# Expert tiles of 32 rows in four column groups, in place of 64 rows in two, in a mixture-of-experts stage on one core

## The chip, the core and the metric

The kernel runs on 1 core of one Trainium2 chip. The metric is the device time of one execution in microseconds. Three runs of the kernel before took 712.14, 713.40 and 714.58 us; their median is 713.4 us.

## What is computed

The reference is one layer of a diffusion backbone on two groups of tokens, 128 context tokens and 256 latent tokens, 384 in all, 1024 wide, in float32. Adaptive norms, a latent attention beside a Fourier mixer, and a merge of the two come first. The change is in what follows, a mixture of 16 experts of which each token takes two:

```python
def hier_moe(h, w_rg, b_rg, w_re, b_re, w_gate, w_up, w_down):
    ...
    combine = jnp.sum(jax.nn.one_hot(expert_idx, N_EXPERTS, dtype=jnp.float32) * e_w[..., None], axis=1)
    a = jnp.einsum('nd,edf->nef', t, w_gate)
    u = jnp.einsum('nd,edf->nef', t, w_up)
    act = jax.nn.silu(a) * u * combine.astype(t.dtype)[..., None]
    y = jnp.einsum('nef,efd->nd', act, w_down)
```

Gate and up of an expert are 1024 x 512 each, down is 512 x 1024: three matrices of 2 MB, 48 of them. The kernel computes only the two experts that a token is routed to, 768 rows in all.

## The kernel before, in words

The front part (to about 409 us) makes the modulations, the attention, the Fourier branch and the router. At its end VectorE holds, for each token, the two slots to which its row goes, and a table `tab` in SBUF: the number of tiles of each expert (entries 0 to 15), the index of its first tile (16 to 31) and two more running sums. A tile is SLOTS = 64 rows of one expert; an expert with n rows has ceil(n / 64) tiles, at least one.

GpSimd scatters the normalised rows of the 384 tokens twice into a DRAM tensor `slots` (L616), where each tile has its own 64 rows. The rows of the very first tile are not read back from there but gathered by a one-hot matmul (L925).

Then the expert stage runs, on all engines at once, each in its own program with a loop over experts: five rounds of three experts (e mod 3 is the slot s of the weights' buffers) and the last one behind it. Tiles are counted from 0 through all experts, and semaphores carry these counts.

- SyncE (L515 to L595) does all transfers. There are three slots of three 2 MB pieces (gate, up, down). `expert` (L567) waits until up of expert e's last tile is done, then issues the rows and gate and up of expert e + 3, then waits for the results of e and stores them (`store`, L551, two transfers per tile), then issues down of e + 3.
- TensorE (L928 to L1001): per tile, `tile` (L938) does gate and up, 2 x 8 x 2 matmuls of 128x64 weights (the rows of the tile, transposed) against 256 columns, two column groups side by side (L947); then `between`, which transposes the rows of the next tile (L932); then the two transposes of the activations (L953), and down, 4 x 2 matmuls of 512 columns (L961). `expert` (L965) reads three table entries into registers (L380, L381, L967), runs the first tile, and branches: over the second and third copies of `tile` if the expert has one tile (the branch is recorded at L990), or into them. A third copy in a loop does tiles 3 and on.
- ScalarE (L1512 to L1553): exp(-gate) (L1519), the copy of the transposed rows (L1515) and of the transposed activations (L1522).
- VectorE (L1313 to L1343): 1 + exp, reciprocal, times gate, times up (L1316 to L1323), then the copy of down's result (L1327), which waits for the store that last used its buffer.

The first tile of each expert has its own result buffer `ye[s]` with a semaphore; later tiles share one.

At the end all results are in `slots`; VectorE sees this at L1349, GpSimd gathers two rows for each token (L622), and ScalarE and VectorE weight and add them (L1354 to L1358).

Of the kernel before, what the change touches and what calls it, by code (L numbers as in the profile page):

```python
# [54 lines left out]
C_RC, C_RS, C_DESC, C_STEP, C_EARLIER, C_IOTA = 1792, 1824, 1856, 1860, 1866, 2122  # L55
NCON = 2186


def constants():
# [6 lines left out]
    t[:, C_STEP:C_STEP + 6] = np.array([-1] + [SLOTS * k for k in range(1, MAX_TILES)])[None, :]  # L66
# [18 lines left out]
    t[:, C_IOTA:C_IOTA + SLOTS] = np.arange(SLOTS)[None, :]  # L85
# [110 lines left out]
def program(nc, a):  # L196
    ctx = ExitStack()
    with ctx:
# [18 lines left out]
        tri, steps6 = con[:, C_TRI:C_TRI + P], con[:, C_STEP:C_STEP + 6]  # L217
        iota = con[:, C_IOTA:C_IOTA + SLOTS]
# [50 lines left out]
        xg = work[:, 0:3072].rearrange("p (s j n) -> p s j n", s=ESLOTS, j=2)  # L269
        xeT = work[:, 3072:3584].rearrange("p (i g s) -> p i g s", i=4, g=2)  # L270
        eg = work[:, 3584:3840]
        tile0 = work[:, 3584:3776].rearrange("p (t n) -> p t n", t=NT)
        actv = work[:, 3840:4096]
        actT = work[:, 4096:4352].rearrange("p (j g s) -> p j g s", j=2, g=2)

        ye = hT[:, :, :].rearrange("p a b -> p (a b)").rearrange("p (s n) -> p s n", n=512)
# [35 lines left out]
        over = rtake(NE * 6, "p (e k) -> p e k", e=NE)  # L312
# [28 lines left out]
        t_g, t_u, t_xeTp, t_xeTs = map(sem, ("t_gate", "t_up", "t_xeT_psum", "t_xeT_sbuf"))  # L341
# [36 lines left out]
        def routed(eng, e):  # L378

            return (eng.value_load(tab[0:1, bass.ds(16 + e, 1)], min_val=0, max_val=ALL_TILES),  # L380
                    eng.value_load(tab[0:1, bass.ds(e, 1)], min_val=1, max_val=MAX_TILES))  # L381

# [3 lines left out]
        def _(sp):  # L386
# [41 lines left out]
            wd = a["w_exp_down"][0].rearrange("e (g p j) n -> p e g (j n)", g=2, p=P)  # L428
# [7 lines left out]
            def load_down(e, s):  # L436
                sp.dma_start(piece(3 * s + 2).rearrange("p (g m) -> p g m", g=2), wd[:, e]).then_inc(d_dn[s], 16)
# [27 lines left out]
            cuts = [parts * q // 4 for q in range(5)]  # L465
            for q, done in enumerate(d_y0 + [d_ymore]):
# [46 lines left out]
            load_gate(2, 2)  # L513

            def rows(t):  # L515
                t = nc.s_assert_within(t, 0, ALL_TILES - 1, skip_runtime_bounds_check_because=
                                       "16 experts' counts, 768 in all, are at most 28 tiles")
                return sp.snap(t * SLOTS)

            def load_tile(row, s, j, done):  # L520

                sp.dma_start(xg[:, s, j, :], slots[bass.ds(row, SLOTS), :].rearrange("s (g n) -> (s g) n", g=2)).then_inc(done, 16)

            def count_only(s, dst):

                sp.dma_start(dst[0:1, :], a["const_table"][0:1, 0:512]).then_inc(d_xg[s], 16)

            def second(first, tiles, s, spare):
                with sp.If(tiles > 1):
                    load_tile(rows(first + 1), s, 1, d_xg[s])  # L530
                with sp.If(tiles < 2):
                    count_only(s, spare)

            def load_rows(row, first, tiles, s):

                load_tile(row, s, 0, d_xg[s])
                second(first, tiles, s, xg[:, s, 1, :])
# [3 lines left out]
            load_up(2, 2)  # L541

            second(*routed(sp, 0), 0, yTt[:, 512:1024])
            first, tiles = routed(sp, 1)
            load_rows(rows(first), first, tiles, 1)
            load_down(2, 2)
            first, tiles = routed(sp, 2)
            load_rows(rows(first), first, tiles, 2)
            count_only(0, yTt[:, 0:512])

            def store(T2, row, buf, done):  # L551

# [1030 lines left out]
```

## Time and profile before

| | |
|---|---|
| median of three runs | 713.4 us |
| the profiled execution | 714.72 us |
| its span | 712.8 us |
| TensorE busy | 606.8 us, 85% |
| VectorE busy | 263.9 us, 37% |
| ScalarE busy | 109.3 us, 15% |
| moved by the DMA queues | 186.84 MB, mean 262 GB/s |
| first gate and up matmul | 414.0 us |
| all results stored | 690.1 us |

All times of the trace are microseconds from the start of the span. PE is TensorE's matmul side and PEld its loading of weights; a name with q (PEldq, SPq) is an engine's sequencer, which runs register, branch and DMA-issuing instructions. An engine's busy time counts only its computing instructions. A busy TensorE is not one at its peak: the duration of one matmul includes its way through the array, so a row's mean is longer than the distance to the next.

### The profile page before, as it was taken

What the parts mean: (1) busy time and instruction counts of PE and PEld (TensorE: products, weight loads), DVE (VectorE), ACT (ScalarE), POOL (GpSimd) and SP (SyncE); (2) the same over time, 40 slices, a digit from 0 to 9 for tenths busy, and PEclk for the clock granted to TensorE, in tenths of its full rate; (3) what the DMA queues carried; (4) which work ended last, traced back from release to release, by engine and by line L of the source; (5) the groups of instructions that cost most, each with busy time, mean ns of one, the idle gap of its engine ahead of it and who ended that gap; (6) DMA issues with size and microseconds to landing.
All of it is one profiled execution on the core that took longest, in us unless ns stands there. A gap on an engine that the chain in (4) does not pass through costs nothing.

```text
span 712.8 us, 9073 instructions
## 1 busy us (share of the span) xinstructions
PE 606.8 (85%) x3069; PEld 334.4 (47%) x3070; DVE 263.9 (37%) x574; ACT 109.3 (15%) x286; POOL 14.4 (2%) x20
## 2 busy tenths in 40 slices
PE   2699998889999999999998477777899999999940
PEld 2145554444555555555445244444464545455510
DVE  2110124685575555523183512222132322323226
ACT  3011123233222222100023010000001010101001
POOL 1000000000000000000000200000000000000011
PEclk9889999999999999999998798999899999999985
DMA  8998177002716251910947689999988999999225
GB/s 321 406 368 317 47 250 311 0 7 112 287 67 254 102 227 41 400 41 20 325 191 305 268 330 389 394 390 424 416 337 320 427 335 427 424 420 423 76 64 221
DMA packets 36460, 186.84 MB, mean 262 GB/s; under 512 B 5746, under 2 KB 6286, under 8 KB 25027
## 3 DMA queue, kind: packets, MB, share of 16 engines
q1 hardware_dynamic: 34690, 180.00, 64.0%
q0 software_dynamic: 1728, 6.29, 2.4%
q8 instruction: 26, 0.43, 0.2%
q14 instruction: 16, 0.12, 0.0%
HBM read 168.27 MB, written 18.01 MB: 261 GB/s over the span
## 4 chain that ended last, share of the span: by engine, by line
PE 45%; issue 40%; DVE 6%; DMA 4%; ACT 2%; DVEq 1%; POOL 1%; SPq 1%; POOLq 0%; ACTq 0%
PE bank L812 11%; PE bank L881 6%; DMA big<-in_w_mod 3%; PE bank L675 3%; PE bank L677 3%; PE bank L866 3%; PE bank L868 3%; PE bank L645 3%; PE bank L784 2%; PE bank L834 2%; PE bank L676 2%; PE bank L709 1%; PE bank L758 1%; PE bank L822 1%; DVEq L1009 1%
## 5 line engine op out<-in xcount | busy, mean ns | idle before, releaser
L947 PE MATMUL bank<-big,work 128*64 128x256 f32 x1280 | 152.0, 399 | 21.2 <-issue 21.2
L947 PEld LDWEIGHTS bank<-big,work 128*64 128x64 f32 x1280 | 101.9, 144 | 76.7 <-issue 39.5
L812 PE MATMUL bank<-hT,big 128*128 128x384 f32 x256 | 87.0, 488 | 1.7 <-ACT big L1448 1.7
L961 PE MATMUL bank<-big,work 128*64 128x512 f32 x320 | 73.1, 598 | 12.8 <-ACT work L1522 12.8
L812 PEld LDWEIGHTS bank<-hT,big 128*128 128x128 f32 x256 | 47.8, 190 | 36.1 <-ACT big L1448 3.6
L1327 DVE COPY hT<-bank 128x512 f32<-128x512 f32 x20 | 13.8, 692 | 98.3 <-PE bank L961 98.3
L961 PEld LDWEIGHTS bank<-big,work 128*64 128x64 f32 x320 | 22.2, 137 | 50.8 <-issue 38.5
L881 PE MATMUL bank<-big 128*128 128x512 f32 x96 | 41.4, 592 | 0.0
L1160 DVE RECIPROCAL big<-big 128x384 f32<-128x384 f32 x16 | 40.8, 2553 | 1.2
L1316 DVE TENSOR_SCALAR work<-work 128x256 f32<-128x256 f32 x20 | 5.9, 295 | 94.6 <-ACT work L1519 94.6
L1318 DVE RECIPROCAL work<-work 128x256 f32<-128x256 f32 x20 | 35.1, 1753 | 1.7 <-issue 0.4
L1519 ACT ACTIVATE work<-bank 128x256 f32<-128x256 f32 x20 | 7.7, 384 | 173.2 <-PE bank L947 173.2
L881 PEld LDWEIGHTS bank<-big 128*128 128x128 f32 x96 | 18.3, 190 | 22.7 <-issue 22.2
L645 PE MATMUL bank<-big 128*32 128x512 f32 x192 | 24.8, 645 | 4.6 <-DMA big<-in_w_mod 4.6
L675 PE MATMUL bank<-big,hT 128*128 128x512 f32 x48 | 26.3, 632 | 2.1 <-DVE hT L1054 2.1
L1137 DVE TENSOR_REDUCE small<-bank 128x1 f32<-128x384 f32 (+1 forms) x24 | 11.2, 466 | 39.4 <-PE bank L784 39.2
L677 PE MATMUL bank<-big,hT 128*128 128x512 f32 x48 | 25.4, 612 | 0.0
L1515 ACT ACTIVATE work<-bank 128x512 f32<-128x512 f32 x20 | 11.9, 597 | 70.5 <-PE bank L932 70.5
L866 PE MATMUL bank<-big 128*128 128x384 f32 x64 | 22.1, 488 | 0.7 <-DVE big L1164 0.7
L1463 ACT ACTIVATE big<-bank,small 128x384 f32<-128x384 f32 (+1 forms) x24 | 12.2, 509 | 47.6 <-DVE small L1139 47.6
L1063 DVE TENSOR_SCALAR small<-small 128x2 f32<-128x2 f32 x3 | 0.5, 170 | 50.7 <-ACT small L1368 50.7
L784 PE MATMUL bank<-big 96*128 96x384 f32 (+1 forms) x48 | 18.2, 463 | 1.2 <-ACT big L1426 1.2
(199 smaller groups left out, 585.0 us busy)
## 6 DMA issues: line engine op xcount, KB each, us to landing
big<-in_w_exp_gate SPq DMA_DIRECT2D x16, 2048.0 KB, 12.3
big<-in_w_exp_up SPq DMA_DIRECT2D x16, 2048.0 KB, 15.5
big<-in_w_exp_down SPq DMA_DIRECT2D x16, 2048.0 KB, 16.0
big<-in_w_mod SPq DMA_DIRECT2D x12, 2048.0 KB, 12.0
big<-in_w_in SPq DMA_DIRECT2D x4, 2048.0 KB, 15.9
slots<-yTt SPq DMA_DIRECT2D x3, 2048.0 KB, 20.8
slots<-hT SPq DMA_DIRECT2D x40, 128.0 KB, 12.0
work<-slots SPq DMA_DIRECT2D x19, 256.0 KB
```

What stands on the lines that cost most here:

```text
L645: i = mm(bank[32 * g:32 * g + 32, :], (c32_late if j else c32)[:, k, :], rpiece((f"mod{j}", q), 2048)[:, k % 2, 512 * g:512 * g + 512], st ...
L675: mm(B[b][:, :], lhs, w[:, 0:512], start=(k == 0), stop=(k == KC - 1))
L677: i = mm(B[7 if t == 0 else b + 2][:, :], lhs, w[:, 800:1312], start=(k == 0), stop=(k == KC - 1))
L784: mm(B[1 + u % 2][:, 0:kn], qT[0:QKH, h, t * P:(t + 1) * P], kT[0:QKH, h, k0:k0 + kn], start=True, stop=True).then_inc(*PE.mark(f"S {u}"))
L812: i = mm(bank[:, 0:NTOK], w[:, k, c0:c0 + P], hT[:, k, :], start=(k == 0), stop=(k == KC - 1))
L866: mm(B[1 + c % 2][:, 0:NTOK], wa[:, k, c * P:(c + 1) * P], oT[:, k, :], start=(k == 0), stop=(k == 3))
L868: i = mm(B[3 + c % 2][:, 0:NTOK], (wf_a[:, k, :] if k < 3 else wf_b)[:, c * P:(c + 1) * P], yT[:, k, :], start=(k == 0), stop=(k == 3))
L881: i = mm(B[OB[t][half]][:, :], uT[:, k, t * P:(t + 1) * P], w, start=(k == 0), stop=(k == KC - 1))
L947: i = mm(B[4 * w][SLOTS * g:SLOTS * (g + 1), 0:256], xeT[:, k % 4, k // 4, :], wgu[:, w, k, g * 256:(g + 1) * 256], start=(k == 0), stop=( ...
L961: i = mm(B[1][SLOTS * g:SLOTS * (g + 1), :], actT[:, f % 2, f // 2, :], wdn[:, f, g * 512:(g + 1) * 512], start=(f == 0), stop=(f == 3))
L1160: nc.vector.reciprocal(gates[:, c, :], gates[:, c, :])
L1318: nc.vector.reciprocal(eg, eg)
```

## The change

SLOTS becomes 32, so a tile has 32 rows. With CG = P // SLOTS = 4, each matmul of the stage takes a quarter of its columns in one of four column groups. Gate and up are computed together in one bank: group g reads, of every 512 columns of gate and of up, the columns g, g + 4, g + 8 and so on. Row f of down then belongs to group f mod 4, so that down's rows 4p to 4p + 3, 16 KB in one piece, go to partition p. Rows move to and from `slots` in 1 KB parts, four per row.

The order on TensorE becomes: gate and up of the next tile, the transposes of the rows behind it, down of the tile before, the transpose of the next tile's activations. The first tile of an expert is begun at the end of the expert before. `expert` has five gate-and-up blocks (three copies, one in a loop, one for the next expert) in place of three. Stores move from SyncE to ScalarE, four per tile. SyncE refills a slot when gate and up of the last tile of an expert are done. Up and down of expert 2 are issued at "logT 2" in place of behind the scatter. The first two tiles' rows are fetched or gathered in a pair.

```diff
-SLOTS = 64
+SLOTS = 32
 MAX_TILES = NTOK // SLOTS
 ALL_TILES = NE + 2 * NTOK // SLOTS
+CG = P // SLOTS
+PAIRS = 2
...
-            wd = a["w_exp_down"][0].rearrange("e (g p j) n -> p e g (j n)", g=2, p=P)
+            wd = a["w_exp_down"][0].rearrange("e (p g) n -> p e (g n)", g=CG)
...
-            cuts = [parts * q // 4 for q in range(5)]
-            for q, done in enumerate(d_y0 + [d_ymore]):
+            cuts = [parts * q // (ESLOTS + CG) for q in range(ESLOTS + CG + 1)]
+            for q, done in enumerate(d_y0 + CG * [d_ymore]):
...
+            sp.wait_ge(*PE.at("logT 2"))
+            load_up(2, 2)
+            load_down(2, 2)
...
             def expert(e, s):
                 first, tiles = routed(sp, e)
                 next_first, next_tiles = routed(sp, e + ESLOTS)
-                next_row, last = rows(next_first), sp.snap(first + tiles)
-
-                def refill():
-
-                    load_rows(next_row, next_first, next_tiles, s)
-                    load_gate(e + ESLOTS, s)
-                    load_up(e + ESLOTS, s)
-
-                with sp.If(tiles < 3):
-                    sp.wait_ge(t_u, last)
-                    refill()
-                results(e, s, first, tiles)
-                with sp.If(tiles > 2):
-                    refill()
+                long_expert(s, first, tiles)
+                sp.wait_ge(t_gu, sp.snap(first + tiles))
+                load_rows(next_first, next_tiles, s)
+                load_gate(e + ESLOTS, s)
+                load_up(e + ESLOTS, s)
+                sp.wait_ge(t_y, sp.snap(first + tiles))
                 load_down(e + ESLOTS, s)
...
             def rows_T(s, j, rows_in):
 
                 pe.wait_ge(*rows_in)
-                for q in range(4):
+                for q in range(2):
                     i = tr(B[2][:, q * P:(q + 1) * P], xg[:, s, j, q * P:(q + 1) * P], ident)
                 i.then_inc(t_xeTp, 1)
...
-            def tile(T1, s, weights_in, between):
+            def gate_up(T1, s, arrived_gu):
                 wgu = big[:, 3 * s * PIECE:(3 * s + 2) * PIECE].rearrange("p (w k n) -> p w k n", w=2, k=KC)
+
+                pe.wait_ge(t_xeTs, T1)
+                pe.wait_ge(d_gu[s], arrived_gu)
+                for k in range(KC):
+                    for g in range(CG):
+                        i = mm(B[0][SLOTS * g:SLOTS * (g + 1), 0:256], xeT[:, k % 2, k // 2, :], wgu[:, :, k, g:512:CG],
+                               start=(k == 0), stop=(k == KC - 1))
+                i.then_inc(t_gu, 1)
+
+            def down(T1, s, arrived_dn):
                 wdn = piece(3 * s + 2).rearrange("p (k n) -> p k n", n=D)
...
+                pe.wait_ge(t_aTs, T1)
+                pe.wait_ge(d_dn[s], arrived_dn)
+                pe.wait_ge(t_ye, T1)
+                for f in range(CG):
+                    for g in range(CG):
+                        i = mm(B[1][SLOTS * g:SLOTS * (g + 1), 0:256], actT[:, f, :], wdn[:, f, g * 256:(g + 1) * 256],
+                               start=(f == 0), stop=(f == CG - 1))
+                i.then_inc(t_y, 1)
+
+            def act_T(T1):
+
                 pe.wait_ge(t_act, T1)
...
+                tr(B[3][:, 0:P], actv, ident).then_inc(t_aTp, 1)
...
             def expert(e, s, n, last=False):
+
                 first, tiles = routed(pe, e)
                 more = pe.value_load(tab[0:1, bass.ds(33 + e, 1)], min_val=0, max_val=ALL_TILES)
...
+                def tile(m, next_rows):
+
+                    gate_up(pe.snap(first + (m + 1)), s, gu)
+                    next_rows()
+                    down(pe.snap(first + m), s, dn)
+                    act_T(pe.snap(first + (m + 1)))
...
                 with pe.If(tiles > 1):
-                    tile(pe.snap(first + 2), s, (n_gu, n_dn), after_second)
+                    tile(1, lambda: rows_after(2))
                     with pe.If(tiles > 2):
-                        with pe.Fori(2, tiles) as j:
-                            rows_T(s, 1, (d_xmore, pe.snap((more + j) * 16 - 16)))
-                            tile(pe.snap(first + j + 1), s, (n_gu, n_dn), lambda: None)
-                        next_expert()
-
+                        tile(2, lambda: rows_after(3))
+                        with pe.If(tiles > 3):
+                            tile(3, rows_after_pairs)
+                            with pe.If(tiles > 4):
+                                with pe.Fori(4, tiles) as j:
+                                    rows_T(s, 3, (d_xmore, pe.snap((more + j) * 16 - 48)))
+                                    tile(j, lambda: None)
+                                next_expert()
+                if last:
+                    down(pe.snap(first + tiles), s, dn)
+                    return
+                tiles1 = pe.value_load(tab[0:1, bass.ds(e + 1, 1)], min_val=1, max_val=MAX_TILES)
+                T1 = pe.snap(first + tiles + 1)
+                gate_up(T1, s1, times(n1, 32))
+                with pe.If(tiles1 > 1):
+                    rows_T(s1, 1, (d_xg[s1], times(n1, 32)))
+                with pe.If(tiles1 < 2):
+                    rows_T(s2, 0, (d_xg[s2], times(n2, 32)))
+                down(pe.snap(first + tiles), s, dn)
+                act_T(T1)
...
-            def tile(T1, buf, stored):
+            def gated(T1):
 
                 v.wait_ge(t_exp, T1)
                 ts(eg, eg, 1.0, None, ALU.add)
                 order()
                 nc.vector.reciprocal(eg, eg)
                 order()
...
+                tt(eg, eg, B[0][:, 0:P], ALU.mult)
+                order()
+                tt(actv, eg, B[0][:, P:2 * P], ALU.mult).then_inc(t_act, 1)
+
+            def result(T1, buf, stored):
+
                 v.wait_ge(*stored)
                 v.wait_ge(t_y, T1)
-                cp(ye[:, buf, :], B[1][:, :]).then_inc(t_ye, 1)
...
+                cp(ye[:, buf, :], B[1][:, 0:256]).then_inc(t_ye, 1)
...
+            def store(t, buf, done):
+
+                act.wait_ge(t_ye, act.snap(t + 2))
+                row = tile_row(act, t)
+                for g in range(CG):
+                    act.dma_start(slots[bass.ds(row, SLOTS), g * 256:(g + 1) * 256], ye[SLOTS * g:SLOTS * (g + 1), buf, :]).then_inc(done, 16)
```

On VectorE and ScalarE the loop over experts has the same new shape: the work on the next tile, then the result or the store of the tile before.

## Rows read from the trace of the kernel before

**Rows 1.** The page: the span, and TensorE's busy time

```profile
span 712.8 us, 9073 instructions
...
PE 606.8 (85%) x3069; PEld 334.4 (47%) x3070; DVE 263.9 (37%) x574; ACT 109.3 (15%) x286; POOL 14.4 (2%) x20
```

**Rows 2.** Windows of the expert stage: busy time by engine, granted clock, DMA share, GB/s

```profile
410.00:530.00 120.00, 93.48 (x619) 53.26 (x620) 25.56 (x39) 9.38 (x22) 0.77 (x1) 0.90 0.98 393
530.00:590.00 60.00, 56.87 (x427) 31.97 (x424) 17.88 (x25) 6.28 (x15) 0.00 (x0) 1.00 0.89 345
590.00:660.00 70.00, 66.28 (x502) 38.31 (x500) 20.84 (x30) 7.53 (x18) 0.00 (x0) 1.00 1.01 423
```

**Rows 3.** Timeline of one tile: start, duration, engine, line, idle before

```profile
540.44 7.08 PE L947 MATMUL bank<-big,work 128*64 128x256 f32 x64
...
544.11 0.39 ACT L1519 ACTIVATE work<-bank 128x256 f32<-128x256 f32 x1 [7.21 <-PE bank L947]
...
547.56 0.42 DVE L1323 TENSOR_TENSOR work<-work,bank 128x256 f32<-128x256 f32 x1 [0.42 <-PE bank L947]
...
548.04 0.44 PE L953 MATMUL bank<-con,work 128*128 128x128 f32 x2
...
549.07 3.65 PE L961 MATMUL bank<-big,work 128*64 128x512 f32 x16 [0.59 <-ACT work L1522]
...
552.55 1.25 PE L947 MATMUL bank<-big,work 128*64 128x256 f32 x10
```

**Rows 4.** TensorE's branch at L990, in five windows: duration min/median/max, first and last

```profile
L990 PEldq COMPARE_BRANCH  x1: 5416/5416/5416, 425.1 to 425.1; - x1
...
L990 PEldq COMPARE_BRANCH  x1: 4633/4633/4633, 444.5 to 444.5; - x1
...
L990 PEldq COMPARE_BRANCH  x1: 6105/6105/6105, 474.7 to 474.7; - x1
...
L990 PEldq COMPARE_BRANCH  x1: 5055/5055/5055, 493.5 to 493.5; - x1
...
L990 PEldq COMPARE_BRANCH  x11: 65/213/330, 512.6 to 670.6; - x11
```

**Rows 5.** TensorE's timeline: gate and up behind four idle times

```profile
414.00 8.81 PE L947 MATMUL bank<-big,work 128*64 128x256 f32 x64 [3.91 <-issue]
...
451.69 8.81 PE L947 MATMUL bank<-big,work 128*64 128x256 f32 x64 [3.63 <-issue]
...
483.39 8.49 PE L947 MATMUL bank<-big,work 128*64 128x256 f32 x64 [5.16 <-issue]
...
501.15 9.84 PE L947 MATMUL bank<-big,work 128*64 128x256 f32 x64 [4.06 <-issue]
```

**Rows 6.** The page's group of L645, matmuls in four column groups

```profile
L645 PE MATMUL bank<-big 128*32 128x512 f32 x192 | 24.8, 645 | 4.6 <-DMA big<-in_w_mod 4.6
```

**Rows 7.** Timeline at the stage's end: the last store, and what waited for it

```profile
687.18 1.14 SPq L555 DMA_DIRECT2D slots<-hT  x2
690.13 0.17 DVE L1349 COPY small<-small 128x3 f32<-128x3 f32 x1 [3.13 <-DMA slots<-hT]
```

**Rows 8.** TensorE's register loads at one expert, and all of one line

```profile
L381 PEldq TENSOR_LOAD <-tab x1: 303/303/303, 550.3 to 550.3; - x1
...
L967 PEldq TENSOR_LOAD <-tab x1: 303/303/303, 551.1 to 551.1; - x1
...
L967 PEldq TENSOR_LOAD <-tab x16: 297/306/856, 412.6 to 660.6; - x16
```

**Rows 9.** VectorE's instructions by line: L1202, L1215 (steps of 32 bytes), L1320, L1323 (8 bytes)

```profile
L1202 DVE TENSOR_TENSOR big<-x_sb,big x6: 683/689/692, 359.7 to 379.7; 128x512 f32<-128x512 f32 x6
...
L1215 DVE SCALAR_TENSOR_TENSOR hT<-big,small x6: 1132/1143/1155, 362.8 to 384.1; 128x512 f32<-128x512 f32 x6
...
L1320 DVE TENSOR_TENSOR work<-work,bank x20: 420/422/422, 422.0 to 680.3; 128x256 f32<-128x256 f32 x20
...
L1323 DVE TENSOR_TENSOR work<-work,bank x20: 420/422/423, 422.9 to 681.1; 128x256 f32<-128x256 f32 x20
```

More of the change, by code:

```diff
@@ L381, in routed, with tile_row @@
                     eng.value_load(tab[0:1, bass.ds(e, 1)], min_val=1, max_val=MAX_TILES))
+        def tile_row(eng, t):
+            t = nc.s_assert_within(t, 0, ALL_TILES - 1, skip_runtime_bounds_check_because=
+                                   "16 experts' counts, 768 in all, are at most 40 tiles")
+            return eng.snap(t * SLOTS)
         block = ctx.enter_context(nc.Block())
@@ L513, in _ @@
             load_gate(2, 2)
[L515 to L522, printed above, removed]
+            sp.wait_ge(*PE.at("logT 2"))
@@ L545, in _ @@
[L545 to L548, printed above, removed]
[L549 to L565 removed]
+            load_rows(*routed(sp, 1), 1)
@@ L989, in expert, with rows_after @@
-                tile(pe.snap(first + 1), s, (n_gu, n_dn), after_first)
+                    rows_T(s1, 0, (d_xg[s1], times(n1, 32)))
+                def tile(m, next_rows):
[3 more added lines that the diff above has]
+                    act_T(pe.snap(first + (m + 1)))
+                def rows_after(m):
+                    with pe.If(tiles > m):
+                        rows_T(s, m, rows_in)
+                    with pe.If(tiles < m + 1):
+                        next_expert()
@@ L1540, in expert, with tile @@
+            def expert(e, s, last=False):
+                first, tiles = routed(act, e)
+                def tile(T1):
+                    gate_exp(T1)
+                    rows_T(act.snap(T1 + 1))
+                    act_T(T1)
                 with act.If(tiles > 1):
-                    tile(act.snap(first + 2), after_second)
+                    tile(act.snap(first + 2))
+                    store(first, s, d_y0[s])
                     with act.If(tiles > 2):
                         with act.Fori(2, tiles) as j:
-                            rows_T(act.snap(first + j + 1))
-                            tile(act.snap(first + j + 1), lambda: None)
-                        if not last:
-                            rows_T(act.snap(first + tiles + 1))
@@ L1549, in _ @@
-            rows_T(1, gathered=True)
+                            tile(act.snap(first + j + 1))
+                            store(first + j - 1, ESLOTS, d_ymore)
+                if not last:
+                    tile(act.snap(first + tiles + 1))
+                with act.If(tiles < 2):
+                    store(first, s, d_y0[s])
+                with act.If(tiles > 1):
+                    store(first + tiles - 1, ESLOTS, d_ymore)
+            rows_T(1, gathered=True)
+            gate_exp(1)
@@ L1550, in _ @@
+            tiles0 = act.value_load(tab[0:1, 0:1], min_val=1, max_val=MAX_TILES)
+            with act.If(tiles0 > 1):
+                rows_T(2, gathered=True)
+            with act.If(tiles0 < 2):
+                rows_T(2)
+            act_T(1)
             with act.Fori(0, NE // ESLOTS) as g:
                 for s in range(ESLOTS):
[L1552 to L1553 removed]
+                    expert(g * ESLOTS + s, s)
@@ L1555, in _ @@
+            expert(NE - 1, (NE - 1) % ESLOTS, last=True)
             for t in range(NT):
```

208 lines of the change are left out of this document (94 added, 114 removed).

## The prediction

> **What bounds the kernel now.** Three views, in this order. The page gives a span of 712.8 us with TensorE busy for 607 [rows 1]; the profiled execution took 714.72 us, 1.9 above its span and 1.3 above the median of the three runs. The windows of the expert stage show TensorE busy for 93 of 120, 57 of 60 and 66 of 70 us, while the queues of the weights move 393, 345 and 423 GB/s [rows 2]: two limits lie close together. The timeline of one tile of 64 rows [rows 3] shows 12.1 us from one start to the next (540.44 to 552.55): gate and up 7.08, then the chain of ScalarE and VectorE, then down 3.65. Twenty such tiles are 242 of the stage's 276 us (414.0 to 690.1). The rest is in four places where TensorE waits for a branch of its own sequencer [rows 4] and starts cold afterwards [rows 5]. Nothing that the change touches ahead of 409 us is late now, so all of the sum is made from the stage's start.
>
> **How many tiles.** The reference's router, run on its own inputs, sends 33, 12, 5, 22, 35, 52, 87, 36, 81, 46, 42, 27, 55, 37, 114 and 84 rows to the sixteen experts. In 64s that is 20 tiles, and 20 the trace has; in 32s it is 33: by expert 2 1 1 1 2 2 3 2 3 2 2 1 2 2 4 3, so four experts with one tile, eight with two, three with three and one with four.
>
> **A tile's own work.** Four column groups run side by side: at L645 a 128*32 matmul of 512 columns takes 645 ns, and 192 of them keep TensorE busy for only 24.8 us together [rows 6]. So gate and up of a tile are 16 steps in place of 32, half of 7.08: 3.54 us. This holds if a step of four elements between columns costs nothing (below). Down halves to 1.8. The chain from the last column to the transposes of the activations is 3.45 us now, from 544.11 to the end of L1323; at 128 columns its width-dependent part of 2.6 halves, so 2.15, with 0.35 for the starts: 2.5. Down of the tile before and the next rows' two transposes (2.0 together) now lie beside it and are hidden; if the chain were shorter they would be the path. With 0.2 for the transposes and hand-overs a tile costs 3.54 + 2.5 + 0.2 = 6.24, and 33 tiles 205.9 us. VectorE's copies, now 256 wide, and ScalarE's four store issues (about 0.57 each, from 1.14 for two [rows 7]) fit beside the next gate and up, 2.3 against 3.5: nothing. On SP, stores no longer stand ahead of the loads, and it waits for nothing new: nothing. A store now lands on another queue; its bound from below is the 1.8 us of an idle queue at the end [rows 7], and up to 12 behind weights would cost some 2 x 6 at experts with several tiles: I take nothing, and keep 12 for the range. Up and down of expert 2 are issued some 20 us earlier, which only helps a queue that isn't the bound. The zero fill of the slots shrinks and is cut in seven, the table of tile counts grows by 96 columns (0.1 us twice), and the one-hot gather has the same columns in quarters: nothing, as they precede a start that still waits for the loads.
>
> **What the new order uncovers.** At each expert TensorE's sequencer loads three numbers from the table, 0.76 us apart (550.3, 551.1 [rows 8]). Now they run beside down, whose 32 instructions are already queued: they cost nothing. In the new order what stands ahead of them is act_T, one transpose behind a wait; the loads begin when the chain is done, and gate and up stands behind them. Where nothing was queued the trace has this case: gate and up of the first tile starts at 414.00 behind an idle time of 3.91 [rows 5], with the three loads in it. So 16 x 2.3 = 36.5 us, 15 times one more load and a branch (0.97) = 14.6, and 2.0 for the first ones (856 against 306 ns [rows 8]): 53.1 us.
>
> **Code.** A matmul in float32 is two LDWEIGHTS and two MATMUL (1280 for 20 tiles of 32 calls). The loop over experts holds three copies of a tile per expert, about 1,700 instructions in all; the new one holds five gate-and-up blocks and five downs per expert, (5 x 128 + 5 x 64 + 50 + 50) x 3 = 3,200. An expert of one tile skips some 800 instructions, one of two 600, one of three 400. The trace prices a skip in code not yet at hand: 5.42, 4.63, 6.11 and 5.06 us, mean 5.30, against 0.21 at hand [rows 4]; they fall in the first two rounds, the eleven branches after 512 us take 0.33 at most. The old loop thus stays at hand from the third round on. Whether one twice as long does, no row shows: between 6 skips (two rounds alone) and 15 (each expert but the one with four tiles), and I take 15, since the old one needed two rounds to settle and the new skips reach further. 15 x 5.1 = 76.5 us, all on the path, as the skip stands between act_T and gate and up.
>
> The Trainium skill, "Runtime: NRT & Kernel Launch", Instruction fetch mechanics, says that TensorE's instruction memory is a FIFO of 128 KiB or 2048 instructions in blocks of 256, and that a taken branch outside it waits for a fetch. By that rule the old loop fits and the new one doesn't: 807 us, where a memory that held both would give 744. The trace agrees as far as the old loop goes.
>
> **Clock.** After idle times of 3.6 to 5.2 us gate and up took 8.81, 8.81, 8.49 and 9.84 in place of 7.08 [rows 5], on average 1.9 more: the granted clock is 0.90 over that stretch and 1.00 later [rows 2], so part of it ran at 1.2 of 2.4 GHz. Behind each skip and at the first tile: 16 x 1.9 = 30.4.
>
> **Sum.** The first gate and up can start at 411.3 in place of 414.0 (one load in place of three). 411.3 + 205.9 + 53.1 + 76.5 + 30.4 + 1.8 (the last down) = 779.0; a copy 0.5, four issues 2.3, the landing 1.8: 783.6. From there to the end it is 22.7 as now (690.13 to 712.8). Span 806.3, execution 808.2, less 1.3 for the median: 807 us. The weights aren't the bound then: 39 pieces of 2.1 MB and 9 MB of rows at 423 GB/s [rows 2] are 215 us, against 368.
>
> **Rivals.**
> 1. Strided reads. Gate and up's moving operand now steps 16 bytes. No row shows TensorE doing so. On VectorE a step of 8 bytes is free (L1323 422 ns, L1320 422), and one of 32 bytes takes 1143 ns where 689 do for the same width [rows 9]: 1.66 times. Bounds for TensorE: 1.0 and 2.0, a gain excluded. In the sum I take 1.0, because a column of float32 is wanted only every 0.83 ns there (3.54 us over 16 steps of 256). At 1.66 the tiles cost 77 more: 884. At 2.0 they cost 117 more and the slow clock is hidden: 893. I put it at 890.
> The Trainium skill, "SBUF — State Buffer", Door 1: The DMA port swizzle, speaks of lines of 16 bytes that want two hits each for full bandwidth; by that gate and up would be slower here, a rule against this change.
> 2. Settled code. If the loop stays at hand after two rounds, nine skips fall away with their cold starts, 9 x 7.0 = 63: 744. For it: the old loop settled. Against: twice the length.
> 3. No skip costs at all, or hardly one: 105 less, but idle times of 3.4 us still cool the clock (3.63 did [rows 5]), some 10: 712, no change. Against it: four of six skips in the first two rounds now cost.
> 4. Faster. If the sequencer runs ahead of act_T's wait, loads and skips hide beside the chain as they now hide under down. Its place is the wait for the activations; it decides once TensorE needs less for an expert (2.06 x 6.24 = 12.9) than the weights do (215 / 13 = 16.5). Then the last weights land near 639, up of expert 14 20 us earlier, and seven tiles follow, 44 us: 663, + 5 + 22.7 + 0.6: 691. Against it: the 3.91 us at the first tile, which loads that had run ahead would not have cost.
>
> **Chances.** Forecast 0.45, rival 1 0.28, rival 2 0.12, rival 3 0.08, rival 4 0.07. Differences under 0.3% (2.1 us) can't be told from none. Rival 3 is split: faster 0.10, same 0.03, slower 0.87. The range goes from rival 2 with 2 us of play, 742, to rival 1 with a few late stores, 897; rivals 3 and 4 (0.15) stay outside.
>
> **What would show it.** TensorE's branches of over 4 us: some 15 if right, through to the end of the loop; six or none under rivals 2 and 3; and transfers of the instruction queue all along. MATMULs of gate and up, 128*32 by 256: a tile's group of 64 a pass near 3.5 us warm; near 6 to 7 under rival 1. Idle time ahead of gate and up by "issue" of 3.4 us at an expert with one tile, without a skip's; none under rival 4. The weights' queue below 350 GB/s over the stage. A span under 730 would prove me wrong on the skips, one over 850 on the strided reads.

## The result, and the profile after

The changed kernel takes 950.6 us, median of four runs (949.58 to 951.77), against 713.2 for the kernel before: 1.333 times as long, 95% interval 1.330 to 1.336. The forecast was 807, in a range of 742 to 897. The direction was right; the time lies above the whole range. The kernel before runs in two states, which took 695 to 704 and 707 to 716 us in the sessions of the experiments, and its four executions here, like the profiled one, lie in the slower: against the faster the ratio would be some 1.36 (an estimate, 950.6 over 700).

The page of the changed kernel, which answers to [rows 1]: the span, TensorE's busy time, the queue that brings TensorE's instructions, the chain of waits.

```profile
span 947.8 us, 12996 instructions
...
PE 693.4 (73%) x4654; PEld 323.7 (34%) x4655; DVE 263.9 (28%) x639; ACT 115.1 (12%) x326; POOL 14.5 (2%) x20
...
q8 instruction: 75, 1.23, 0.5%
...
issue 56%; PE 33%; DVE 4%; DMA 3%; ACT 1%; DVEq 1%; POOL 1%; SPq 0%; POOLq 0%; ACTq 0%
```

Two terms are to be seen at once: "issue", time in which TensorE waited for nothing that the profile records as work, and 75 fetches of 16 KB of instructions where the kernel before had 26 (its page: `q8 instruction: 26, 0.43, 0.2%`). The groups by line between 405 and 925 us give the size of both: gate and up (L941) is busy for 246.8 us and sits idle ahead of itself for 173.3.

```profile
L941 PE MATMUL bank<-big,work 128*32 128x256 f32 x2112 | 246.8, 633 | 173.3 <-issue 172.1 <-ACT work L1558 1.2
...
L953 PE MATMUL bank<-big,work 128*32 128x256 f32 x1056 | 65.1, 388 | 3.3 <-issue 3.3
```

Windows of the expert stage, as in [rows 2]; the last three columns are the granted clock, the DMA share and GB/s. The queues move 185 to 250 GB/s, where the kernel before moved 345 to 423: TensorE no longer waits for weights in this stage.

```profile
410.00:530.00 120.00, 64.32 (x625) 24.53 (x617) 14.77 (x34) 6.58 (x21) 0.00 (x0) 0.78 0.65 250
530.00:600.00 70.00, 45.63 (x448) 17.46 (x452) 8.63 (x20) 3.76 (x12) 0.00 (x0) 0.81 0.48 185
```

The timeline of one tile, as in [rows 3], at an expert with two tiles:

```profile
547.20 7.44 PE L941 MATMUL bank<-big,work 128*32 128x256 f32 x64 [2.26 <-issue]
554.57 0.44 PE L928 MATMUL bank<-con,work 128*128 128x128 f32 x2
...
554.94 1.93 PE L953 MATMUL bank<-big,work 128*32 128x256 f32 x32
...
557.03 0.33 PE L960 MATMUL bank<-con,work 128*128 128x128 f32 x1 [0.16 <-DVE work L1349]
...
562.90 0.66 PE L941 MATMUL bank<-big,work 128*32 128x256 f32 x4 [5.54 <-issue]
```

Half the work of an old tile, yet gate and up takes 7.44 us, more than the 7.08 of [rows 3]. The chain behind it, from 554.64 to 557.36, is 2.72. All 33 tiles are like this one: 7.43 to 7.60 and 2.71 to 2.75, right behind a long idle time too. What differs is the idle time ahead, 2.2 us where only loads stand in it, and up to 18.82. TensorE's branches over the tiles that an expert doesn't have (L994, L996, L998) and back to the loop's head (L1025), as in [rows 4]: duration minimum, median, maximum, then first and last.

```profile
L994 PEldq COMPARE_BRANCH  x16: 68/77/6975, 418.0 to 894.0; - x16
L996 PEldq COMPARE_BRANCH  x12: 68/5550/7085, 428.3 to 904.2; - x12
L998 PEldq COMPARE_BRANCH  x4: 67/4983/7079, 604.3 to 914.4; - x4
L1025 PEldq COMPARE_BRANCH  x5: 67/5137/5776, 485.4 to 891.9; - x5
```

Nineteen of them take 3.4 us or more, 113 us together, from 428 to 914 us: all through the loop. The stage then adds up: start 405.7, 33 x 7.46 = 246, 33 x 2.73 = 90, 172 idle, 6.6 from the last transpose to the end of the last down (a slow branch of 3.4 in it), 921; 26.5 from there to the end.

### The profile page after: what moved, and what is told of

It is laid out like the page before. It is cut to its first block, busy times and chain, and to the rows that moved or that the text cites. A ratio compares the mean times of both kernels' runs of the same rounds, so it can differ in the third digit from the quotient of the medians.

```text
span 947.8 us, 12996 instructions
## 1 busy us (share of the span) xinstructions
PE 693.4 (73%) x4654; PEld 323.7 (34%) x4655; DVE 263.9 (28%) x639; ACT 115.1 (12%) x326; POOL 14.5 (2%) x20
## 4 chain that ended last, share of the span: by engine, by line
issue 56%; PE 33%; DVE 4%; DMA 3%; ACT 1%; DVEq 1%; POOL 1%; SPq 0%; POOLq 0%; ACTq 0%
PE bank L806 8%; PE bank L875 4%; DMA big<-in_w_mod 2%; PE bank L669 2%; PE bank L860 2%; PE bank L671 2%; PE bank L862 2%; PE bank L639 2%; PE bank L778 2%; PE bank L828 2%; PE bank L670 1%; PE bank L703 1%; PE bank L752 1%; PE bank L816 1%; DVEq L1036 1%
## 5 line engine op out<-in xcount | busy, mean ns | idle before, releaser
L941 PE MATMUL bank<-big,work 128*32 128x256 f32 x2112 | 246.8, 633 | 173.3 <-issue 172.1
L941 PEld LDWEIGHTS bank<-big,work 128*32 128x32 f32 x2112 | 84.0, 135 | 310.8 <-issue 309.4
L1343 DVE TENSOR_SCALAR work<-work 128x128 f32<-128x128 f32 x33 | 7.5, 228 | 420.4 <-ACT work L1563 420.4
L953 PE MATMUL bank<-big,work 128*32 128x256 f32 x1056 | 65.1, 388 | 3.3 <-issue 3.3
L1563 ACT ACTIVATE work<-bank 128x128 f32<-128x128 f32 x33 | 9.2, 278 | 411.5 <-PE bank L941 411.5
L953 PEld LDWEIGHTS bank<-big,work 128*32 128x32 f32 x1056 | 31.7, 111 | 26.1 <-issue 9.5
L1345 DVE RECIPROCAL work<-work 128x128 f32<-128x128 f32 x33 | 31.4, 953 | 2.4
L1355 DVE COPY hT<-bank 128x256 f32<-128x256 f32 x33 | 14.0, 424 | 16.9 <-issue 10.0
L928 PEld LDWEIGHTS bank<-con,work 128*128 128x128 f32 x68 | 6.9, 141 | 30.8 <-issue 29.3
L828 PE MATMUL bank<-big,work 128*64 128x128 f32 x112 | 17.2, 283 | 0.0
```

Of the source, the lines that this page charges most:

```text
L828: i = mm(o, vv[:, s, h * VH:(h + 1) * VH], pT[:, u % 2, n * P:(n + 1) * P], start=(n == 0), stop=(n == len(slots) - 1))
L941: i = mm(B[0][SLOTS * g:SLOTS * (g + 1), 0:256], xeT[:, k % 2, k // 2, :], wgu[:, :, k, g:512:CG], start=(k == 0), stop=(k == KC - 1))
L953: i = mm(B[1][SLOTS * g:SLOTS * (g + 1), 0:256], actT[:, f, :], wdn[:, f, g * 256:(g + 1) * 256], start=(f == 0), stop=(f == CG - 1))
L1345: nc.vector.reciprocal(eg, eg)
```

## The experiments

They ran later, on three chips, each beside the kernel before, and each ratio is to executions of it that took 695 to 704 us. On this basis the changed kernel would stand near 1.36, so its 1.333 can't be set beside these ratios without an error of some 0.025; the microseconds can be set beside 950.6. The expectations up to e7 were written against 1.333 and 713 us.

| run | median, us | ratio | 95% interval |
|---|---|---|---|
| e1_contig | 875.7 | 1.254 | 1.249 to 1.260 |
| e2_step8 | 878.1 | 1.257 | 1.251 to 1.263 |
| e3_before_step16 | 842.1 | 1.205 | 1.200 to 1.211 |
| e4_short | 845.0 | 1.209 | 1.205 to 1.214 |
| e5_loads | 910.0 | 1.300 | 1.293 to 1.307 |
| e6_step8_short | 750.9 | 1.072 | 1.064 to 1.080 |
| e7_step8_short_loads | 709.6 | 1.017 | 1.011 to 1.022 |
| e8_contig_short_loads | 710.3 | 1.016 | 1.012 to 1.020 |
| e9_two_loads | 707.5 | 1.013 | 1.010 to 1.017 |
| e12_silu | 703.0 | 1.006 | 1.003 to 1.008 |
| e16_before_silu | 697.9 | 0.998 | 0.995 to 1.002 |
| e10_pad384 | 911.9 | 1.305 | 1.300 to 1.311 |
| e11_pad960 | 909.6 | 1.303 | 1.297 to 1.310 |
| e13_pad256 | 907.7 | 1.296 | 1.288 to 1.304 |
| e14_pad384_moved | 893.7 | 1.278 | 1.271 to 1.286 |
| e17_pad256_moved | 847.8 | 1.211 | 1.205 to 1.218 |
| e15_before_moved | 787.9 | 1.125 | 1.119 to 1.131 |
| e18_before_moved256 | 699.1 | 0.999 | 0.996 to 1.002 |

### The step between columns

**e1_contig** undoes the step alone, and gives down's rows the order that belongs to it:

```diff
-wgu[:, :, k, g:512:CG]
+wgu[:, :, k, g * P:(g + 1) * P]
-wd = a["w_exp_down"][0].rearrange("e (p g) n -> p e (g n)", g=CG)
+wd = a["w_exp_down"][0].rearrange("e (g p) n -> p e g n", g=CG)
```

> The changed kernel with one thing undone: each column group of gate and up reads 128 neighbouring columns in place of every fourth one (down's weights then come in four pieces of 4 KB per partition). Theory (a step of 16 bytes between columns is what makes a tile's gate and up 7.46 us): 64 MATMULs back at 3.5 to 3.9 us where TensorE is warm, about 5.5 behind a skip, since the slow clock would show again there; 33 x 3.7 saved, some 18 x 1.9 given back: 850 to 865 us. Rival (four column groups with two segments of 128 columns are slow by themselves, whatever the step): gate and up stays at 7.46 and the time at 950.

Gate and up of a tile falls to 3.66 us where TensorE is warm. Here two tiles, the second behind a slow branch:

```profile
574.22 3.66 PE L941 MATMUL bank<-big,work 128*32 128x256 f32 x64
...
588.02 4.93 PE L941 MATMUL bank<-big,work 128*32 128x256 f32 x64 [7.42 <-issue]
```

The group of L941 is busy for 170.1 us in place of 246.8, and 33 x 3.66 would be 121: the clock takes 49 of it, more than the 34 expected, since 26 of the 33 tiles, not only those behind a skip, run at 4.9 to 6.4 us. So the time, 875.7 us, lies 11 above the range of the theory. The windows show it, a granted clock of 0.72 and 0.76 between the two levels of 1.2 and 2.4 GHz, against 0.90 and 1.00 in [rows 2]:

```profile
L941 PE MATMUL bank<-big,work 128*32 128x256 f32 x2112 | 170.1, 491 | 170.4 <-issue 169.3 <-ACT work L1558 1.2
...
405.00:530.00 125.00, 65.78 (x798) 32.81 (x790) 18.15 (x48) 8.61 (x28) 3.81 (x4) 0.72 0.77 297
530.00:700.00 170.00, 100.72 (x1287) 52.30 (x1287) 28.31 (x66) 12.01 (x39) 0.00 (x0) 0.76 0.60 221
```

**e2_step8** reads every second column of one half:

```diff
-wgu[:, :, k, g:512:CG]
+wgu[:, :, k, g // 2 * 256 + g % 2:g // 2 * 256 + 256:2]
```

> The changed kernel with a step of 8 bytes (every second column of one half) in place of 16; down's weights in two pieces of 8 KB. If what counts is that two columns of one group share a line of 16 bytes, gate and up is as fast as with neighbouring columns and the time that of e1_contig within 3 us. If any step costs, 7.46 us stays and the time is 950; if the cost grows with the distance, gate and up lies near 5.5 and the time near 900.

3.82 to 3.94 us warm, 5% over neighbouring columns, and 878.1 us, within 3 us of e1_contig as the first theory said. A step of 8 bytes is nearly free and one of 16 halves the rate.

**e3_before_step16** puts the step into the kernel before, two column groups, 64 rows:

```diff
-wgu[:, w, k, g * 256:(g + 1) * 256]
+wgu[:, w, k, :].rearrange("p (q j g) -> p g j q", j=2, g=2)[:, g]
```

> The kernel before, tiles of 64 rows in two column groups, with only the step of 16 bytes (and the down weights in one piece of 16 KB that belongs to it). If the step halves the rate of every column group, gate and up of a tile goes from 7.08 to about 14 us: 20 x 7 = 140 more, 850 us. If the limit is one that the column groups share, two of them with a step read no more per ns than they are allowed, gate and up stays near 7.1 and the time at 713. The pieces of 16 KB by themselves: nothing, under either theory.

```profile
597.35 14.60 PE L947 MATMUL bank<-big,work 128*64 128x256 f32 x64
```

14.60 against the 7.08 of [rows 3], 2.06 times. So it is the rate of each column group that halves, with two groups as with four (7.46 against 3.66, 2.04 times), and not a limit that they share; and the run is 142 us longer than the kernel before, against 140 from the step alone in the first theory, so the piece of 16 KB per partition brings next to nothing. The Trainium skill, "SBUF — State Buffer", Door 1: The DMA port swizzle, has lines of 16 bytes that want two hits each; steps of 4, 8 and 16 bytes at 3.66, 3.85 and 7.46 us agree with it.

### The length of TensorE's loop, and where it stands

**e4_short** keeps the step and puts the tiles after an expert's first into one runtime loop:

```diff
 with pe.If(tiles > 1):
-    tile(1, lambda: rows_after(2))
-    with pe.If(tiles > 2):
-        tile(2, lambda: rows_after(3))
...
+    with pe.Fori(1, tiles) as j:
+        gate_up(pe.snap(first + j + 1), s, gu)
...
+        down(pe.snap(first + j), s, dn)
+        act_T(pe.snap(first + j + 1))
```

> The changed kernel, step of 16 bytes and all, with TensorE's tiles after an expert's first in one runtime loop in place of four copies: the loop over experts has some 1,500 TensorE instructions in place of 3,200. Theory (a loop of that length stays at hand after it was run once, a longer one never does): branches over 4 us fall from 17 to 6 or fewer, none after the second round, and the loads behind a jump back no longer stall; 172 us of idle time ahead of gate and up become some 85: 860 to 870 us. Rival (each far taken branch costs 6 us, whatever the length): as many of them as there are, time 945 to 955.

No branch over 0.5 us is left in the stage, and 65.5 us idle time in place of 173.3; the time, 845.0 us, is better than the 860 to 870 of the theory:

```profile
L941 PE MATMUL bank<-big,work 128*32 128x256 f32 x2112 | 248.1, 633 | 65.5 <-issue 64.3 <-ACT work L1549 1.2
```

So the short loop takes away 108 us of the 173. Slow code was more than that, some 125 (below): the runtime loop has registers and a branch of its own, 1.1 us ahead of each of its 17 tiles, which the four copies had not. That it is the length was the theory for **e10_pad384** and **e11_pad960**, which add instructions that are never run to e4_short:

```diff
+if s == 0 and not last:
+    with pe.If(tiles > MAX_TILES - 1):
+        for _ in range(96):   # 240 in e11_pad960, 64 in e13_pad256
+            mm(B[5][0:SLOTS, 0:256], xeT[:, 0, 0, :], piece(0)[:, 0:256], start=True, stop=True)
```

> e4_short with 384 TensorE instructions that are never run, in one place of the loop over experts, jumped over once a round: a loop of some 1,880. Theory (the length of the loop decides, 1,863 of the kernel before settled after two rounds): branches over 3 us in the first two rounds at most, four or fewer, ratio 1.21 to 1.24. Rival (what decides is how far a branch jumps): the pad's branch misses in each of the five rounds, 1.24 to 1.25.

> The same with 960 such instructions, a loop of some 2,450. Theory (a loop over 2,048 is never at hand as a whole): slow branches in every round, the pad's, the one back to the loop's head and some of the skips of experts with few tiles, 10 or more in all, and loads that stall behind a jump: 60 to 100 us, ratio 1.29 to 1.35. Rival (distance alone): the pad's branch once a round, five of 5 to 7 us: 1.25.

Both cost the same, with 12 and 10 slow branches. The expectation of e10_pad384 fell: its loop should have settled as that of the kernel before does. (Its text has 1,880 and 1,863 instructions for the two; the built programs have 1,822 and 1,726.) **e13_pad256** made it shorter than those, 1,694, and **e14_pad384_moved** and **e15_before_moved** left the length alone and put 32 such matmuls, never run, ahead of the loop. These four ask whether length or place counts.

> e4_short with 256 never-run TensorE instructions in the loop: 1,694 in all, under the 1,726 of the kernel before. Length theory (a loop up to about 1,726 to 1,822 settles, a longer one doesn't): slow branches in the first two rounds at most, ratio 1.21 to 1.24. Rival (the pad itself is what can't be jumped over, whatever the loop's length: a jump over more than one block of fetched code): its branch is slow in each round, and the one back to the head too, ratio near 1.30 as with 384.

> e10_pad384 with 128 never-run TensorE instructions ahead of the loop, which moves the loop's head by 131 places. Length theory: as e10_pad384, ratio 1.30 to 1.31, with other branches slow. Position theory (what counts is how many blocks of 256 the loop lies in, and with the head moved it is another number): the branch back to the head settles or, if it was at hand nowhere, still more branches are slow: a ratio under 1.27 or over 1.33.

> The kernel before with its loop's head 134 places later. Length theory: 1,726 settle wherever they stand: four to six slow branches in the first two rounds, ratio 1.00 to 1.01 (one load and a branch more ahead of the loop). Position theory: slow branches in every round, ten or more, ratio 1.06 to 1.10.

e13_pad256 has nine slow branches, as its rival said, though its loop is shorter than the one before. e14_pad384_moved has nine in place of twelve and lies between its two theories. And the kernel before itself, its loop 134 places later and nothing in the loop touched, is 12.5% slower: twelve slow branches, 77 us, where [rows 4] had four. The branches of e15_before_moved, over tiles and back to the head:

```profile
L990 PEldq COMPARE_BRANCH  x16: 65/2654/6889, 427.2 to 750.2; - x16
...
L1002 PEldq COMPARE_BRANCH  x5: 67/7437/7952, 465.3 to 738.6; - x5
```

One rule fits all the placements run so far: a loop stays at hand when it touches at most seven blocks of 256 instructions. The places are counted in the built programs (a matmul in float32 is four instructions, a transpose two, a conditional branch two, anything else one), and the blocks from a start that is fitted: in this count any start from 21 to 50 places ahead of the program's first instruction fits all runs of this document, and the last column takes 24. With six or eight blocks of 256 no start fits.

| run | loop's first place | instructions in the loop | at hand after two rounds | blocks |
|---|---|---|---|---|
| kernel before | 2,797 | 1,726 | yes | 7 |
| e4_short | 3,013 | 1,435 | yes | 7 |
| e15_before_moved | 2,931 | 1,726 | no | 8 |
| e13_pad256 | 3,013 | 1,694 | no | 8 |
| e10_pad384 | 3,013 | 1,822 | no | 8 |
| e14_pad384_moved | 3,144 | 1,822 | no | 8 |
| e11_pad960 | 3,013 | 2,398 | no | 11 |
| changed kernel | 3,013 | 3,233 | no | 14 |
| e17_pad256_moved | 3,120 | 1,694 | yes | 7 |
| e18_before_moved256 | 3,051 | 1,726 | yes | 7 |

The rule was found after the first eight, so the last two had to bear it out: the same two loops, moved so that they touch seven again.

> e13_pad256, the same loop of 1,694 instructions with the same pad, its head 107 places later. Rule of blocks (the loop now lies in seven blocks of 256 and not in eight): no slow branch from the third round on, nine before become two or three, none back to the head; ratio 1.21 to 1.23 where e13_pad256 had 1.296. Rivals (the length, or the pad itself, is what costs): nine slow branches again, 1.29 to 1.30.

> The kernel before with its loop's head 254 places later, almost one block. Rule of blocks: it stands as in the kernel before, in seven blocks: four to six slow branches, none from the third round on, ratio 0.99 to 1.01 where e15_before_moved (134 places) had 1.125. Rival (what cost in e15_before_moved was the jump and the load ahead of the loop, or any move): ten or more slow branches and 1.08 to 1.13 again.

Both hold: 1.296 became 1.211, with no branch over 0.6 us, and 1.125 became 0.999, with four slow ones in the first two rounds, as in [rows 4]. The jump and the load ahead of the loop, which e15_before_moved and e18_before_moved256 share, therefore cost nothing to speak of. The branches of e13_pad256 (first) over its pad and back to the head, and the same ones of e17_pad256_moved:

```profile
L978 PEldq COMPARE_BRANCH  x5: 3311/3605/6327, 423.0 to 756.9; - x5
...
L1019 PEldq COMPARE_BRANCH  x5: 67/6312/6634, 478.0 to 852.7; - x5
```

```profile
L978 PEldq COMPARE_BRANCH  x5: 208/208/545, 422.7 to 700.0; - x5
```

The fetches of instructions (count, MB, share) say the same: e15_before_moved, e18_before_moved256, e13_pad256, e17_pad256_moved.

```profile
q8 instruction: 56, 0.92, 0.5%
```

```profile
q8 instruction: 27, 0.44, 0.3%
```

```profile
q8 instruction: 55, 0.90, 0.4%
```

```profile
q8 instruction: 19, 0.31, 0.1%
```

The placements show that the place counts beside the length; they don't fix the size of a block, as six blocks of 320 or five of 384 fit them just as well. For 256 speaks the number of fetches: 18 of them bring the 4,775 instructions of e4_short, 265 each. The Trainium skill, "Runtime: NRT & Kernel Launch", Instruction fetch mechanics, gives TensorE a memory of 2048 instructions in blocks of 256. The blocks agree; of the eight, seven are what a loop here could use. Why not all eight, no run shows. Nor is the number of fetches until a loop settles fixed: the loop of the kernel before, at the same place, had four slow branches and 26 fetches in its own trace, but two and 19 in those of e3_before_step16 and e16_before_silu.

### The register loads, and all repairs together

**e5_loads** loads the next expert's numbers ahead of the wait for the activations:

```diff
 down(pe.snap(first + tiles), s, dn)
+pe.reg_mov(r_tiles, tiles1)
+fetch(e + 1)
 act_T(T1)
```

> The changed kernel with one thing moved: TensorE's sequencer loads the four numbers of the next expert ahead of its wait for the activations (after down is queued) and keeps them in registers. Theory (loads stand uncovered behind that wait, 2.2 us an expert and 0.7 once more): idle time ahead of gate and up falls from 172 to some 125 us, the branches of 4 to 7 us stay as they are: ratio to the kernel before 1.26 to 1.28 in place of 1.333. Rival (the sequencer can't run ahead of what is queued, so that the loads only move the start of the transposes): chain 2.73 us becomes 4.5 to 5 and the ratio stays at 1.33.

Idle time falls from 173.3 to 116.8, but the chain grows from 2.73 to 3.5 or 3.6 us at 15 tiles that have the loads beside them, 12 us: three loads and the moves behind them take longer than the activations. Both theories had a part of it. 44 us less by the trace, 40.6 by the times (950.6 to 910.0), which is what the first theory forecast (0.05 to 0.07 of 713 us); its ratio of 1.26 to 1.28 was missed only because 1.300 is on the other basis.

**e6_step8_short**, **e7_step8_short_loads** and **e8_contig_short_loads** put the parts together. **e9_two_loads** is e7 with one load less, and **e12_silu** is e9 with ScalarE's Silu in place of exp, addition, reciprocal and a multiplication.

> Step of 8 bytes and the short loop together. If the two costs add, ratio 1.333 less 0.124 (the short loop) less what the step is worth with a warm clock (33 x 3.6 = 119 us, 0.167): 1.04. If the clock stays as low as in e1_contig even without the skips (gate and up at 5.2 us on average), some 45 us of it are given back: 1.10.

> The same with the loads ahead of the wait as well. Idle time ahead of gate and up under 25 us. By the parts 33 x (3.9 + 2.73) + 25 = 244 us for the stage, less than the 276 of before and near the 215 that the weights take: ratio 0.95 to 0.99 with a warm clock, where the weights' queue begins to bound it; 1.00 to 1.03 if the clock stays as low as in e1_contig.

> The same with neighbouring columns, and so down's weights in pieces of 4 KB in place of 8. Gate and up 3.66 in place of 3.85 us: 33 x 0.2 = 6 us less than e7_step8_short_loads while TensorE is the bound, 0.01 in the ratio; nothing, or 5 us more, if the weights' queue is the bound and pieces of 4 KB are slower than those of 8.

> e7_step8_short_loads with one load less per expert on the path: the number that only an expert of five tiles needs is loaded there. In e7 the chain from gate and up to the transposes is 3.5 us in place of 2.73 at the 16 experts' last tiles, since three loads take 0.8 us longer than the activations. Theory (the loads end last there): 2.73 everywhere, 16 x 0.8 = 13 us less, ratio 0.998. Rival (the weights' queue would end last instead): the waits for the weights grow from 4.5 to over 10 us and the ratio stays at 1.01 to 1.02.

> e9_two_loads with a shorter chain: ScalarE gives gate times its sigmoid in one instruction and VectorE only multiplies by up; the addition, the reciprocal of 953 ns and one multiplication are left away. Theory (TensorE's wait for the activations is on the path at each of the 33 tiles): chain 2.1 us, set by rows and down of 2.4 us beside it, and the loads stand uncovered again by some 0.5 us at an expert: 0.3 x 33 less and, with the weights' queue at 425 GB/s, an end near that of the weights: ratio 0.97 to 0.99. Rival (the weights' queue ends last): waits of gate and up for weights over 20 us, ratio unchanged against e9.

```diff
-av(eg, B[0][:, 0:P], ACT.Exp, scale=-1.0).then_inc(t_exp, 1)
+av(eg, B[0][:, 0:P], ACT.Silu).then_inc(t_exp, 1)
```

e6 lies between its two cases, with part of the tiles at 5 to 6 us. In e7 27 of the 33 tiles run warm and 29 us of idle time are left, and still it stays at 1.017, above the 0.95 to 0.99 of the warm case, where the forecast for a low clock had 1.00 to 1.03. e9 takes the loads out of the chain (2.7 again at most tiles, 3.5 in e7) and gains 0.004, which the two intervals can't tell from nothing, where 0.018 was forecast; e12 shortens the chain and gains 0.007. Neighbouring columns (e8) gain nothing: what gate and up saves goes into waits for weights, 11.1 us in place of 4.5. The page of e12_silu, GB/s in 40 slices of 17.5 us, shows what bounds it now, and the waits of TensorE beside it:

```profile
GB/s 327 407 382 336 32 258 192 0 2 119 266 95 216 146 173 68 364 115 0 302 243 209 423 268 228 421 417 421 422 420 422 422 424 423 424 419 364 16 69 222
```

```profile
PE bank L941 <- DMA big<-in_w_exp_up: 16.3, 6, 3.5
```

From 438 to 631 us the queues move 417 to 424 GB/s without a gap, and gate and up waits for weights for 16.3 us; 10.4 in e9. So with everything repaired the weights' queue is what a shorter chain runs into. One kernel more asks whether the chain could have been shortened in the kernel before instead: **e16_before_silu**, the same edit there.

> The kernel before with the short chain of e12_silu. Its chain from gate and up to the transposes stands on the path at each of 20 tiles; without the addition, the reciprocal of some 1.75 us and one multiplication it is 2.5 to 2.9 us shorter, 20 x 2.7 = 54 us off TensorE's path, of which the weights' queue (393, 345 and 423 GB/s in the kernel before) gives back what lies under its own end: last weights near 640, ratio 0.96 to 0.98. If this is so, the shared chain and not the tile is the lever, and tiles of 32 rows with everything repaired (1.0055) lose to it by 3 to 4%. If the weights' queue ended last already: ratio 0.99 to 1.00.

The 0.96 to 0.98 fell, and the run shows what the new order gave away. In the kernel before, exp starts at 544.11 and gate and up ends at 547.52 [rows 3], so the chain runs while TensorE does up. TensorE has next to no gaps in e16 either, windows as above, and a shorter chain wins nothing: from one tile's gate and up to the next it is 12.11 us (534.44 to 546.55), as in [rows 3] (540.44 to 552.55). The other case of the expectation, 0.99 to 1.00 because the weights' queue ends last, has the right number; the queue is full beside it, but TensorE waited for weights for 0.5 us in the whole stage, so it was not the queue that held the tiles.

```profile
530.00:590.00 60.00, 57.20 (x426) 32.05 (x426) 5.15 (x9) 7.56 (x16) 0.00 (x0) 1.00 1.01 424
590.00:655.00 65.00, 61.14 (x448) 34.58 (x448) 5.99 (x11) 8.43 (x18) 0.00 (x0) 1.00 0.86 355
```

```profile
534.44 7.08 PE L947 MATMUL bank<-big,work 128*64 128x256 f32 x64
...
546.55 7.08 PE L947 MATMUL bank<-big,work 128*64 128x256 f32 x64
```

In the changed kernel gate and up end together, and the chain begins only then.

## Why the prediction was wrong

- **Number of tiles, the chain, the stores, the end.** 33 tiles; 2.73 us from the last column to the transposes' end, where 2.5 + 0.2 were forecast (its 3.45 for the old chain is without the 0.42 that L1323 waits for up: with it, 544.11 to 547.98 is 3.87); stores and VectorE's copies cost nothing; 26.5 us from the last down against 27.3. The first gate and up began at 405.7, not at 411.3.
- **Gate and up, 33 x 3.54.** The step that failed: "This holds if a step of four elements between columns costs nothing". The sum took 1.0 between bounds of 1.0 and 2.0; e1 and e3 measured 2.04 and 2.06. It is 33 x 3.9 = 129 us. The stage's end was missed by 142 (921 for 779), and that the two are so close is in part luck: code (49 more) and the last branch and down (5 more) nearly cancel against the clock (30 less), the loads (6) and the earlier start (6). Rival 1 had this mechanism at 0.28, and the argument by which it was put second was wrong: that a column is wanted only every 0.83 ns (by its own figures 0.86, 3.54 us over 16 x 256 columns) says nothing when the step halves the rate of each group.
- **Code, 76.5 us.** The mechanism was right, and so was the number of slow skips, 15; the size was not. Fourteen of them stand ahead of a gate and up and cost 88 us, 6.3 each for 5.1; the last, 3.4, stands ahead of the last down. Not in the sum at all: the branch back to the head, slow four times (21.7 us), and the first load behind it, which stood some 3 to 5 us more each time (15 us). Together 125. The loop's length was given as 1,700 before and 3,200 after, and is 1,726 and 3,233. That the old loop is shorter than 2,048 was not enough for it to settle: at another place it doesn't (e15), and what goes with settling in all placements is at most seven blocks.
- **Loads, 53 us.** 172 less 125 leaves 47.
- **Clock, 30 us.** Nothing in the changed kernel, as rival 1 said: with the step gate and up takes 7.43 to 7.60 us at either level of the clock. Without it the cold clock cost 49 (e1).
- **Rival 1's own price, 890,** was 60 short: 43 from code and loads, 13 because the old tile's 7.08 us is not halved but becomes 3.66, of which 7.46 is the double, 5 from the last branch and down, 3 because it was put at 890 where its own sum has 893, less 6 for the earlier start; 2 or 3 stay open.
- **Rival 4's weights.** Their queue becomes the bound as soon as the rest is repaired (e9, e12), at 703 us, 1.006 of the kernel before, and not 3% below it as the rival's 691 us would be. Its mechanism, loads and skips hidden beside the chain, did not come: where only the loads stand ahead of a gate and up, TensorE still sits idle for 2.2 us.

No version of the 32-row tile beat the kernel before. The best, e12_silu, is 0.3 to 0.8% slower.

## What to carry to other kernels

Look at the step of TensorE's moving operand before anything else: in float32, 8 bytes are nearly free and 16 cost a factor of two, with two column groups as with four. Count a loop's instructions on TensorE in the built program, and count the blocks of 256 that it touches, not only its length (seven was the limit here); an edit ahead of the loop can cost 12%, so a small ratio between two versions may be nothing but the loop's place. And when rows per tile are halved, see which work overlapped inside the old tile: here gate's activation under up.

## What the runs showed of the hardware that was not expected

- Moving a loop by 134 instructions, changing nothing in it, took the kernel before from 1.00 to 1.125; at 254 it was 0.999 again.
- Once code is not at hand, the price is not only the taken branch (mostly 3 to 8 us): in the changed kernel the first load behind each slow jump back stood still for another 3 to 5 us.
- With the step of 16 bytes gate and up is equally fast at a cold and a warm clock, 7.43 to 7.60 us in all 33 tiles: the tile at 504.42 began at a granted clock of 0.50 and took 7.47 us, the one at 594.42 ran at 1.00 throughout and took 7.45.
